# Gate and up of the second block's feed-forward: nine of eleven column groups by seven products of sums

**Profiler page.** One profiled execution on the slowest core, in us unless ns is written; L12 is line 12 of the kernel. 1 busy time (PEld: TensorE's weight loads), 2 busy tenths in 40 slices (PEclk: granted clock), 3 DMA queues, 4 the chain that ended last, 5 costly groups with the idle time before them and its releaser, 6 DMA issues.

```text
span 2284.9 us, 28111 instructions
## 1 busy us (share of the span) xinstructions
PE 2178.6 (95%) x10725; PEld 1646.4 (72%) x10725; DVE 1237.9 (54%) x2390; ACT 875.0 (38%) x1557; POOL 358.3 (16%) x276
## 2 busy tenths in 40 slices
PE   7999998799998999999999999999999999999998
PEld 4786786543436767767788888877677687888887
DVE  4844547621326876675544334469667665453442
ACT  4444544311114455454432222344555634232231
POOL 0111124010002544320000000045433200000000
PEclk9999999989999999999999999999999999999999
DMA  8217301699992222222233332232222123333322
GB/s 304 66 47 234 126 29 48 248 383 409 409 407 94 74 74 56 74 65 66 86 108 102 96 98 92 80 92 83 65 65 75 56 84 92 102 94 100 94 89 76
DMA packets 175581, 288.02 MB, mean 126 GB/s; under 512 B 13486, under 2 KB 125656, under 8 KB 175448
## 3 DMA queue, kind: packets, MB, share of 16 engines
q1 hardware_dynamic: 173152, 278.73, 36.4%
q0 software_dynamic: 1152, 4.19, 0.5%
q10 hardware_dynamic: 1144, 3.29, 0.4%
HBM read 281.98 MB, written 4.19 MB: 125 GB/s over the span
## 4 chain that ended last, share of the span: by engine, by line
PE 78%; DVE 10%; ACT 4%; DMA 4%; issue 2%; SPq 1%; POOL 0%; DVEq 0%; ACTq 0%
PE PS L687 21%; PE PS L689 20%; PE PS L688 20%; PE PS L2497 3%; PE PS L2538 2%; PE PS L1488 2%; PE PS L1470 2%; PE PS L2558 1%; PE PS L1480 1%; DMA AR<-in_w_mod_dram 1%; SPq L3733 1%; PE PS L3292 1%; DVE CO L866 1%; DVE AL L869 1%; PE PS L1122 1%
## 5 line engine op out<-in xcount | busy, mean ns | idle before, releaser
L687 PE MATMUL PS<-OPH,WHI 128*128 128x512 f32 x1192 | 479.4, 402 | 5.5 <-DVE AR L1319 2.8
L638 ACT ACTIVATE WHI<-RAW 128x1024 fp32r<-128x1024 f32 (+2 forms) x282 | 292.9, 1041 | 461.0 <-PE PS L689 452.7
L689 PE MATMUL PS<-OPH,WLO 128*128 128x512 f32 x1192 | 466.5, 391 | 0.0
L688 PE MATMUL PS<-OPL,WHI 128*128 128x512 f32 x1192 | 465.8, 391 | 0.0
L659 DVE TENSOR_TENSOR WLO<-RAW,WHI 128x1024 fp32r<-128x1024 f32 (+1 forms) x187 | 224.2, 1201 | 369.2 <-ACT WHI L638 368.9
L675 POOL TENSOR_TENSOR WLO<-RAW,WHI 128x1024 fp32r<-128x1024 f32 (+1 forms) x95 | 229.9, 2422 | 926.1 <-ACT WHI L638 920.0
L687 PEld LDWEIGHTS PS<-OPH,WHI 128*128 128x128 f32 x1192 | 224.7, 188 | 65.1 <-issue 15.7
L689 PEld LDWEIGHTS PS<-OPH,WLO 128*128 128x128 f32 x1192 | 224.4, 188 | 48.1
L688 PEld LDWEIGHTS PS<-OPL,WHI 128*128 128x128 f32 x1192 | 225.0, 189 | 43.0 <-issue 1.0
L687 PE MATMUL PS<-WHI,OPH 128*128 128x512 f32 (+2 forms) x568 | 226.8, 399 | 8.1 <-DVE OPL L2197 2.5
L689 PE MATMUL PS<-WHI,OPL 128*128 128x512 f32 (+2 forms) x568 | 216.1, 380 | 0.0
(11 more groups left out here) (474 smaller groups left out, 3296.7 us busy)
## 6 DMA issues: line engine op xcount, KB each, us to landing
RAW<-in_w_in_dram SPq DMA_DIRECT2D x102, 512.0 KB, 3.7
RAW<-in_w_ffn_in_dram SPq DMA_DIRECT2D x88, 512.0 KB, 3.5
RAW<-in_w_ffn_out_dram SPq DMA_DIRECT2D x40, 512.0 KB, 3.4
RAW<-in_w_mod_dram SPq DMA_DIRECT2D x36, 512.0 KB, 5.1
ONCE<-in_w_down_dram SPq DMA_DIRECT2D x35, 512.0 KB, 15.7
RX<-in_w_gate_dram SPq DMA_DIRECT2D x29, 512.0 KB, 15.5
RAW<-in_w_out_dram SPq DMA_DIRECT2D x24, 512.0 KB, 3.5
RAW<-in_w_up_dram SPq DMA_DIRECT2D x20, 512.0 KB, 15.8
```

Source lines behind the costliest of these rows:

```text
L638: hi.up(A.e.activation(q.fhi, q.flat, ACT.Copy), ("w", q.i))
L687: T.e.matmul(o, a[0], b[0], start=first, stop=False)
L688: T.e.matmul(o, a[0], b[1], start=False, stop=False)
L689: return T.e.matmul(o, a[1], b[0], start=False, stop=last)
```

**Starting point.**

| what | us |
|---|---|
| three executions timed | 2280.76, 2282.21, 2286.97 (median 2282.21) |
| the profiled execution | 2286.7 |
| its span, first to last instruction | 2284.9 |
| PE busy | 2178.6 |
| DVE, ACT, POOL busy | 1237.9, 875.0, 358.3 |
| the two feed-forwards, each | 361.3 and 361.4 |

**Task.**

```python
h = rms_norm(x, ffn_norm)
gate, up = jnp.split(h @ w_ffn_in, 2, axis=-1)
return x + (jax.nn.silu(gate) * up) @ w_ffn_out
```

**Patch.** For nine of the eleven column groups of each layer the product of [gate|up] weights and input is made by seven products in place of eight (a form of Strassen's scheme). The weights of a group are a 2 x 2 array of blocks (512 features x 256 columns: gate and up, upper and lower rows), the input a 2 x 2 array (512 features x 256 tokens). Each of the seven products is of 512 features, 256 columns and 256 tokens: 24 matmuls of 256 tokens.

- The operands on the input's side (three blocks and four sums) are the same for all groups; they are built once a layer while PE works on the first two groups, which stay as before. For each of four feature tiles DVE norms the rows with their factor (`dve_built`), POOL makes four sums (`pool_built`), ACT the high parts (`act_built`) and DVE the low parts (`dve_built_low`). One buffer, `BUILD`, serves all four, so each waits for the last.
- On the weights' side each of the nine groups needs four sums of its four pieces: three on POOL (`pool_third`, `pool_second`, `pool_fourth`), one on DVE (`dve_first`). The seven operands (three pieces, four sums) are split: high on ACT (`act_form`), low on DVE for five and on POOL for two (`low_of_form`). Pairs of halves are now four in these groups.
- The seven products are combined on DVE (seven additions from PSUM, one copy on ACT), then silu, multiplication and the split of the hidden tile follow, in halves of tokens.
- The output product is cut into five parts, of 4, 4, 4, 4 and 6 hidden tiles in place of 12 and 10, since the operands take the memory where the hidden tiles lay; a part takes half of the eight results at a time in four PSUM banks, 24 matmuls a piece as before. `dve_add` comes five times a layer for each result in place of twice.
- PE's order in a layer: two plain groups, the output product of their four hidden tiles, then part by part two groups (three in the last) and their output product. The seven products of a group go gate_a, T_3, T_2, T_1, gate_b, T_4, up_b.
- The pieces of five of the nine groups lie where the plain groups' operand (`OPH`, `OPL`) lay (`XRAW`), free once those groups are done; before it loads over a piece of the nine groups, SP waits for its split and its sums (`freed`).

```diff
+        def pe_forms(l, c):
+
+            for s in range(7):
+                q, x, b = J["form", l, c, s], OPERAND_OF[s], B.one()
...
+                T.wait_ge(*hi[q.name])
+                T.wait_ge(*lo[q.name])
+                T.wait_ge(*built_hi[l, 3])
+                T.wait_ge(*built_lo[l, 3])
+                for j in range(2):
+                    for k in range(4):
+                        mm = mm3(ps(b)[:, 256 * j:256 * j + 256], (q.hi[:, k, 128 * j:128 * j + 128], q.lo[:, k, 128 * j:128 * j + 128]),
+                                 (SIDE[0][:, x, k, :], SIDE[1][:, x, k, :]), k == 0, k == 3)
+                prod.up(mm, q.name)
+                B.give(b, {GATE_A: (glu_a, ("first", l, c)), T_3: (glu_v, ("u3", l, c)), T_2: (glu_v, ("u2", l, c)),
+                           T_1: (glu_v, ("u4", l, c)), GATE_B: (glu_v, ("c11", l, c)), T_4: (glu_v, ("c21", l, c)),
+                           UP_B: (glu_v, ("c12", l, c))}[s])
+
...
+        def act_built(l, k):
+            A.wait_ge(*built_s[l, k])
+            A.wait_ge(*built_n[l, k])
+            built_hi.up(A.e.activation(SIDE[0][:, 0, k, :], BUILD[:, 0, :], ACT.Copy))
+            built_hi.up(A.e.activation(SIDE[0][:, 1:7, k, :], BUILD[:, 2:8, :], ACT.Copy), (l, k))
...
+        def dve_built(l, k):
...
+            for x in range(2):
+                m = 4 * x + k
+                built_n.up(V.e.scalar_tensor_tensor(BUILD[:, 2 * x:2 * x + 2, :], in_twos(XT[:, m, :]), vc("fn", 8 * l + m),
+                                                    in_twos(RST[:, :]), ALU.mult, ALU.mult), (l, k))
+
+        def dve_built_low(l, k):
+            V.wait_ge(*built_hi[l, k])
+            built_lo.up(V.e.tensor_tensor(SIDE[1][:, 0, k, :], BUILD[:, 0, :], SIDE[0][:, 0, k, :].bitcast(F32), ALU.subtract))
+            built_lo.up(V.e.tensor_tensor(SIDE[1][:, 1:7, k, :], BUILD[:, 2:8, :], SIDE[0][:, 1:7, k, :].bitcast(F32),
+                                          ALU.subtract), (l, k))
...
+        def pool_built(l, k):
+            a11, a21, a12, a22, s1, s2, s3, s4 = (BUILD[:, x, :] for x in range(8))
+            G.wait_ge(*built_n[l, k])
...
+            t = built_s.up(G.e.tensor_tensor(s1, a21, a22, ALU.add))
+            built_s.up(G.e.tensor_tensor(s3, a11, a21, ALU.subtract))
+            G.wait_ge(*t)
+            t = built_s.up(G.e.tensor_tensor(s2, s1, a11, ALU.subtract))
+            G.wait_ge(*t)
+            built_s.up(G.e.tensor_tensor(s4, a12, s2, ALU.subtract), (l, k))
...
+        def act_form(l, c, s):
+            q = J["form", l, c, s]
...
+            hi.up(A.e.activation(q.fhi, q.flat, ACT.Copy), q.name)
...
+        def low_of_form(E, signal_, l, c, s):
+            q = J["form", l, c, s]
+            E.wait_ge(*hi[q.name])
+            signal_.up(E.e.tensor_tensor(q.flo, q.flat, q.fhi.bitcast(F32), ALU.subtract), q.name)
...
+            total_p.up(G.e.tensor_tensor(T3, up_b, up_a, ALU.subtract), (l, c, T_3))
...
+            total_v.up(V.e.tensor_tensor(up_a, up_a, gate_a, ALU.subtract), (l, c, T_1))
...
+            total_p.up(G.e.tensor_tensor(T2, T3, gate_a, ALU.add), (l, c, T_2))
...
+            total_p.up(G.e.tensor_tensor(T4, gate_b, T2, ALU.subtract), (l, c, T_4))
...
+            glu_a.up(A.e.activation(U1, ps(PB["form", l, c, GATE_A]), ACT.Copy), ("first", l, c))
...
+            t = glu_v.up(V.e.tensor_tensor(U2, U1, ps(PB["form", l, c, T_2]), ALU.add), ("u2", l, c))
...
+            glu_v.up(V.e.tensor_tensor(U3, U2, ps(PB["form", l, c, T_3]), ALU.add), ("u3", l, c))
...
+            glu_v.up(V.e.tensor_tensor(C22, U3, d_, ALU.add), ("c22", l, c))
+            glu_v.up(V.e.tensor_tensor(U2, U2, d_, ALU.add), ("u4", l, c))
...
+            glu_v.up(V.e.tensor_tensor(SLU2[0], U1, ps(PB["form", l, c, GATE_B]), ALU.add), ("c11", l, c))
...
+            glu_v.up(V.e.tensor_tensor(SLU2[1], U3, ps(PB["form", l, c, T_4]), ALU.add), ("c21", l, c))
...
+            glu_v.up(V.e.tensor_tensor(SLU2[1], SLU2[1], C22, ALU.mult), ("act", l, c, 1))
...
+            t = glu_v.up(V.e.tensor_tensor(U2, U2, ps(PB["form", l, c, UP_B]), ALU.add), ("c12", l, c))
...
+            glu_v.up(V.e.tensor_tensor(SLU2[0], SLU2[0], U2, ALU.mult), ("act", l, c, 0))
...
+            for half in (1, 0):
+                A.wait_ge(*glu_v["act", l, c, half])
+                glu_a.up(A.e.activation(hidden_pair(0, c, half), in_twos(SLU2[half]), ACT.Copy), ("hi", l, c, half))
...
+            for c, both in enumerate(J["ffi", l]):
+                for x, pieces in enumerate(both):
+                    for n, i in enumerate(pieces):
+                        act_hi(i + 3)
+                        u = 4 * c + 2 * x + n
+                        if u in (2, 4, 6):
+                            act_built(l, u // 2 - 1)
...
+            for n in range(len(units)):
+                what, c, s = unit_at(units, n - 1)
+                if (what, s) == ("form", T_3):
+                    act_first(l, c)
+                if (what, s) == ("form", GATE_B):
+                    act_silu_a(l, c)
+                upto = n + 2 if n == 0 else n + 3
+                while due <= min(upto, len(units) - 1):
+                    kind, x, y = units[due]
+                    if kind == "form":
+                        act_form(l, x, y)
+                    else:
+                        act_hi(out_piece(l, x, y) + 1)
+                    due += 1
+                if n >= len(units) - 2:
+                    act_hi(out_piece(l, LAST_PART, PARTS[-1][1] - PARTS[-1][0] - 1) + 2 + n - (len(units) - 2))
+                if n == 0:
+                    act_built(l, 3)
...
+                if (what, s) == ("form", UP_B):
+                    act_hidden(l, c)
...
+            for c, both in enumerate(J["ffi", l]):
+                for x, pieces in enumerate(both):
+                    for n, i in enumerate(pieces):
+                        dve_lo(i + 3)
+                        u = 4 * c + 2 * x + n
+                        if u in (3, 5, 7):
+                            dve_built_low(l, (u - 3) // 2)
+                        if u in (1, 3, 5, 7):
+                            dve_built(l, u // 2)
...
+                if what == "form":
+                    if s == T_2:
+                        dve_u(l, c)
+                    elif s == T_1:
+                        dve_c22(l, c)
+                    elif s == GATE_B:
...
+                while due <= min(n + 2, len(units) - 1):
+                    kind, x, y = units[due]
+                    if kind == "out":
+                        dve_lo(out_piece(l, x, y) + 1)
+                    elif y not in (T_1, GATE_B):
+                        low_of_form(V, lo_v, l, x, y)
+                    if (kind, y) == ("form", GATE_A):
+                        dve_first(l, x)
+                    due += 1
...
+                if n == 1:
+                    dve_built_low(l, 3)
...
+                if what == "form" and s == UP_B:
+                    dve_hidden(l, c)
+                kind, f, y = units[n]
+                if kind == "out" and out_ends(l, f, y)[0]:
+                    dve_ffn_added(l, f, out_ends(l, f, y)[1])
+
+        def dve_ffn_added(l, f, x):
+            key, stat = ("ffo", l, f), f == LAST_PART and l == 0
+            for m in range(4 * x, 4 * x + 4):
+                if stat and m >= 2:
+                    dve_square_added(key, m - 1, SQ5)
+                dve_add(key, m, None)
+                if stat and m:
+                    dve_gained(("an", 1), m - 1)
+            if stat and x:
+                dve_gained(("an", 1), 7)
...
+        def pool_ffn(l):
+            for k in range(4):
+                pool_built(l, k)
+            units = ffn_units(l)
+            for n in range(len(units)):
+                for ahead in (0, 2, 3, 4):
+                    what, c, s = unit_at(units, n + ahead)
+                    if what != "form":
+                        continue
+                    if (ahead, s) == (4, GATE_A):
+                        pool_third(l, c)
+                    elif (ahead, s) == (3, GATE_A):
+                        pool_second(l, c)
+                    elif (ahead, s) == (0, GATE_A):
+                        pool_fourth(l, c)
+                    elif ahead == 2 and s in (T_1, GATE_B):
+                        low_of_form(G, lo_p, l, c, s)
...
+                if q.needs is not None:
+                    Y.wait_ge(*prod["w", q.needs])
...
+                    if p.freed:
+                        for s, event in p.freed():
+                            Y.wait_ge(*s[event])
```

More of the change, by code:

```diff
@@ L269, in plan @@
                 else:
[L270 to L274 removed]
+                    hi, lo = (x[:, 0:m] for x in take_half(q))
                 q.fhi, q.flo = hi, lo
@@ L385, in body @@
         J["out2", l] = plan_col(d["w_out_2"][l])
[L386 to L390 removed]
+        plan_ffn(l)
     signals = []
@@ L3573, in act_ffn @@
[L3573 to L3589 removed]
+        U1, U2, U3, C22 = SQ5[:, 0, :], GTE[:, 0, :], SQ5[:, 1, :], GTE[:, 1, :]
```

(23 more changed lines are left out.)

380 lines of the change are left out of this document (288 added, 92 removed).

**After the run.** Run time went up by 0.51%.

The changed kernel takes 2296.8 us (median of four runs, 2295.28 to 2298.14) against 2283.86 for the kernel before: a ratio of 1.0051 (95% interval 1.0034 to 1.0068), slower by half a per cent. The time lies in the stated range (2262 to 2308) and about 10 us above the forecast of 2287, which was no change. The profiled execution took 2295.55, its span is 2294.2.

The account below looks back on a forecast made before the run. PE alone was taken to bound the feed-forwards. The terms, -28.8 + 20.9 + 3 + 4.6 + 5 = +4.7 us, gave 2291.4 against the profiled execution, 2287 on the median's scale; 8-in-10 range 2262 to 2308.

Parts of the forecast that it names:

- Term 1: PE in the nine groups: seven products take 20.16 us in place of 21.76 a group, -28.8 us over 18 groups.
- a rival, 2316 or more: Products of 256 tokens cost more in place, as weight loads do not fit under them: 2316 or more, chance 0.03.
- Term 2: Operands built beside the first two groups delay their hidden tiles: PE idles 10.4 us a layer, +20.9 us.
- the second round: Second use of the build buffer: the second group's hidden tiles come late, 8.7 us of idle PE at piece 10.
- The first round: First use of the build buffer: gate and up of the first group come later, PE waits 1.7 us before piece 7.
- Term 3: Granted clock falls after the 8.7 us idle of PE: 1.5 us a layer, +3 us (0 to 5).
- Term 4: Between the layers, DVE's chain of residual sums ends 3.1 us later, plus lost clock: +4.6 us once (3 to 6).
- Term 5: DVE and POOL take turns in the nine groups, their work exceeding PE's time: +5 us (0 to 12).
- The sum of work, 21.3 against 20.16 us: In a group, DVE's operations with both operands in SBUF plus POOL's 12.0 us, 1.1 over PE's time, in ten groups.
- turns on every operation: Rival: DVE waits for a whole POOL operation five times a group, 22 us in place of 5: 2304, chance 0.21.
- The building hides: Rival: a tile's building round is 4 us or more shorter, so terms 2 and 3 go: 2262, chance 0.18.

**Why the prediction was right, and where it was not.**

- **Term 1** (-28.8): shown by the dense groups, 20.16 us each. The wider spacing that the rule of the Trainium skill, "TensorE: Matmul & The Clock Gate", section "Back-to-back issue gap", led to (a rival, 2316 or more) did not come: 0.1200 us from start to start over 336 matmuls.
- **Term 2** (+20.9): the second round came out as 7.2 + 1.5 = 8.7 us a layer, the figure forecast, and moving the building took that wait away. The place and its releaser were right; that the size agrees is in part luck. The second group's gate began 2.2 us earlier than in the working, and POOL's first sum of weights, which the working did not have there, put 2.0 back; without it the wait would be near 6.7, an estimate from these two rows that no run tested. The first round missed: 1.7 us were forecast before piece 7, PE waited 0.2, since its low part was done 1.3 us earlier than in the working (1953.6 for 1954.9). Measured: 17.8 for both layers.
- **Term 3** (+3): too small. The slow clock cost 2.7 and 3.4 us behind this wait alone, 6 in both layers, over the end of its range (5); the row it was taken from had a shorter idle (1.9 us of its window of 2), not 7 us. The two windows of that row also give 1.4 us lost (half of 2 and 0.21 of 2), not 1.2.
- **Term 4** (+4.6): 3.7 to the second product, 4.2 to the next matmul on summed squares, L824, L747 before (10.7 us after the last matmul's start in place of 6.5); the sum's size was right.
- **Term 5** (+5): the step that failed. It measured 13 us (3.9 + 1.7 + 0.9 a layer), over the upper end of 12, and not "about 0.5 us a group" spread over the groups; a third place is the 2.0 us that stand in term 2. The sum of work, 21.3 against 20.16 us, was the wrong way to size it: the two places where a late low part meets PE decide. The pair of experiments agree on it: delaying POOL's sums removed 5.6 us a layer at the fourth output product, cutting them 6.6 a layer at both places.

Together: -28.8 + 17.8 + 6 + 4 + 13 = 12, against 11.7 by the ratio; the forecast had +4.7, and term 5 is the difference, as the misses of terms 2 and 3 (3 us each, one down and one up) cancel. The stated range reaches from rival to rival and is 46 us wide, so that the time lies in it says less than the rows above. The rival "turns on every operation" has the right mechanism and the wrong place: DVE's operations did take 2.2 to 3.4 us beside POOL, but nearly all of it was hidden by the lead of two products. "The building hides" was excluded by 8.7 us, and moving the building showed that it could have been had.

What is not settled: no run moved the loads that let POOL's sums start earlier at the fourth output product than at the third; the order of SP's list and the times of landing are read, not tested. Nor was the building tried with two buffers, nor POOL's first sum taken away from beside the second group's hidden tile alone.

**What to carry to other kernels.**

Follow a chain over three engines instruction by instruction, with the order of each queue: it gave the place of a wait of 8.7 us and its size to about 2, where busy shares showed room for all of it. Where such a sum agrees to the tenth, look whether two misses cancel, as here. Where two engines share a resource, look not at the sum of their work but for places where one's burst falls beside the other's last step before PE. A saving that lies in PE's own work is worth its full length only if nothing that was hidden behind the removed work comes out; a few edits of order turned half a per cent of loss into nine tenths of gain.

**What the runs showed of the hardware.**

- DVE's operations on two operands in SBUF and POOL's operations take turns: 128x1024 on DVE took 1.22 us alone and up to 3.4 beside POOL, 128x1536 took 3.95 in place of 1.75 (with the building moved); the sums that read PSUM stayed at 0.68 to 0.69. The Trainium skill, "SBUF — State Buffer", section "SBUF: two separate sides", names the port pair that the two share an exclusive lock, held for a whole instruction; the trace agrees: the delays of DVE are at most 2.2 us, within one of POOL's operations (2.4 us alone for 128x1024), and POOL's own take up to 3.4 beside DVE.
- An idle of PE of 1.9 us between the layers was followed by no slow clock. Those of 3.1 and 4.4 there were followed by a granted clock of 0.50, as was the one of 3.9 at the fourth output product, for some 3 us of work (6 behind the 4.4 in the run with the sums after the hidden tiles); after 7.2 and 1.5 us it lasted 7 to 9 us from the first new matmul. The same wait does not always cost it: with the building moved, the 3.9 us in layer 1 were followed by full clock (1.00 from 2152 to 2160).
